# A decoder layer's merge gates: three products of rounded halves replaced by one plain float32 matmul

## The chip, the cores and the metric

The kernel runs as one program on one core of a Trainium2 chip. The metric is the device time of that core in microseconds (us), from one execution to the next. Five engines work side by side and meet at semaphores: TensorE (PE in the profile; its weight loads are PEld), VectorE (DVE), ScalarE (ACT), GpSimd (POOL) and SyncE (SP), which here only starts DMAs.

## The reference, cut to what matters

One layer with two token mixers (an SSD mixer and a gated linear attention, GLA), joined by per-channel gates, and after them a PEER mixer that fetches single-neuron experts from memory. 512 prompt tokens, 16 meta tokens in front of them and 8 sample tokens go through it; the model width is 1024. The change is in the third and fourth lines here:

```
xn = rmsnorm(x, norm1_w)
z, xbc, dt_raw, q, k, v, g, g_lr, merge = jnp.split(xn @ w_in, splits, axis=-1)
...
gate_ssd, gate_gla = jnp.split(jax.nn.sigmoid(merge), 2, axis=-1)
x = x + (gate_ssd * y_ssd + gate_gla * y_gla) @ w_out
```

`merge` is a projection of `xn` to 2048 channels, 1024 for each gate. `y_ssd = y @ w_ssd_out` (2048 to 1024) and `y_gla = o @ w_gla_out` (1024 to 1024) are made in the same stage. Inputs and outputs are float32.

## The kernel before, in words

The kernel is a row of stages, each a block of instruction streams, one for each engine, with a barrier between blocks: norm, SSD, GLA, gate, merge, out, PEER. Within a block the order on each engine is the order of the code, and semaphores are set and waited for by hand.

Weights stream through two ring buffers. `load_block` (line 114) starts the load of weight block b on SP's queue after block b-2 has been used, so one block loads while the other is read. In `stage_merge` a block is 128x5120 float32 (2560 KB) and holds, for one group j of 128 output channels, the weights of both gates (8 tiles of 128x128 each), of `w_ssd_out` (16 tiles) and of `w_gla_out` (8 tiles).

For each j of 8 TensorE makes four results of 128 channels by 520 tokens (512 prompt, 8 sample), in the order of the list `PARTS`: the SSD output from `yT` (16 tiles deep), the GLA output from `oT` (8 deep), then the two gates from `xnT` (8 deep). Each result is made in two halves of 260 columns, each in a PSUM bank of its own. The two outputs are plain float32 matmuls (line 1185). The gates are made otherwise: VectorE rounds the weights and the activations to float32r (`w_hi`, `x_hi`), takes what the rounding left (`w_lo`, `x_lo`, lines 1216 to 1223), and TensorE adds three products of these halves (lines 1192 to 1194), 24 matmuls for a half of a gate.

ScalarE takes the sigmoid of each half of a gate (line 1205), VectorE multiplies it into the output (line 1230), adds the two terms into `mixT` (line 1232), and then splits the weights of block j+1. At the start of the stage it also splits the eight tiles of `xnT`. TensorE's gates of block j wait for `x_split` and for `w_split`; its next use of a PSUM bank waits for the reader of the bank (`sig_done`, `out_done`). `stage_out` then multiplies `mixT` by `w_out`, adds the residual and normalises; the PEER stage follows.

Of the kernel before, what the change touches and what calls it, by code (L numbers as in the profile page):

```python
# [26 lines left out]
F32R = mybir.dt.float32r  # L27
# [4 lines left out]
P = 128  # L32
D = 1024
KD = D // P
SEQ, NMETA, NSAMP = 512, 16, 8
# [4 lines left out]
COLS = S0 + NSAMP  # L40
HALF = COLS // 2
TOK = SEQ + NSAMP
# [19 lines left out]
def tile_cols(c):  # L62
# [7 lines left out]
FIRST = {kind: next(i for i, x in enumerate(BLOCKS) if x[0] == kind)  # L70
         for kind in ("ssd", "gla", "z", "g", "merge", "out")}
# [34 lines left out]
def load_block(sp, k, b):  # L106

    if b >= len(BLOCKS):
        return
    kind, i = BLOCKS[b]  # L110
    if b >= 2:
        sp.wait_ge(*k.block_used[b - 2])
    src = k.dram["w"][kind][i]
    sp.dma_start(k.ring[b % 2][:, 0:src.shape[1]], src).then_inc(k.block_here[b % 2], 16)


def wait_block(pe, k, b):
    pe.wait_ge(k.block_here[b % 2], 16 * (b // 2 + 1))
# [1024 lines left out]

def stage_merge(nc, k):

    KY = GROUPS * GW // P  # L1150

    PARTS = [(2, 2 * KD, KY, k.yT, 0), (3, 2 * KD + KY, KD, k.oT, 0), (0, 0, KD, None, 0), (1, KD, KD, None, 0)]
    with ExitStack() as ctx:
        sb = lambda n, s, d=F32: ctx.enter_context(nc.sbuf_tensor("m_" + n, s, d, side="right"))
        sem = lambda n: k.sem("m_" + n)
        sig = sb("sig", [P, 2, TOK])
        term = sb("term", [P, TOK])
        x_hi, x_lo = sb("x_hi", [P, KD, TOK], F32R), sb("x_lo", [P, KD, TOK], F32R)
        w_hi, w_lo = sb("w_hi", [P, 2, KD * P], F32R), sb("w_lo", [P, 2, KD * P], F32R)

        ready, sig_done, out_done, x_split, w_split = map(sem, ("ready", "sig_done", "out_done", "x_split", "w_split"))
        k.block_used.update({FIRST["merge"] + j: (ready, 8 * (j + 1)) for j in range(KD)})
        ps = k.ps
        block = ctx.enter_context(nc.Block())

        @block.sync
        def _(sp):
            for b in range(FIRST["merge"], FIRST["out"]):
                load_block(sp, k, b + 2)

        @block.tensor
        def _(pe):
            for j in range(KD):
                b = FIRST["merge"] + j
                wait_block(pe, k, b)
                w = k.ring[b % 2][:, 0:(3 * KD + KY) * P].rearrange("p (k c) -> p k c", c=P)
                for i, k0, n_k, src, at in PARTS:
                    for half, cols in enumerate(TOK_HALVES):
                        out = ps[2 * i + half][:, 0:TOK // 2]
                        if j >= 1:  # L1180

                            pe.wait_ge(sig_done if i < 2 else out_done, 4 * (j - 1) + 2 * (i % 2) + half + 1)
                        if src is not None:
                            for kt in range(n_k):
                                last = nc.tensor.matmul(out, w[:, k0 + kt, :], src[:, kt, at + cols.start:at + cols.stop],  # L1185
                                                        start=kt == 0, stop=kt == n_k - 1)
                        else:
                            pe.wait_ge(x_split, KD)
                            pe.wait_ge(w_split, 2 * j + i + 1)
                            for kt in range(n_k):  # L1190
                                at_w = slice(kt * P, (kt + 1) * P)
                                nc.tensor.matmul(out, w_hi[:, i, at_w], x_hi[:, kt, cols], start=kt == 0, stop=False)  # L1192
                                nc.tensor.matmul(out, w_lo[:, i, at_w], x_hi[:, kt, cols], start=False, stop=False)  # L1193
                                last = nc.tensor.matmul(out, w_hi[:, i, at_w], x_lo[:, kt, cols], start=False, stop=kt == n_k - 1)  # L1194
                        last.then_inc(ready, 1)

        @block.scalar
        def _(act):
            for j in range(KD):
                for i in range(2):  # L1200
                    for half, cols in enumerate(TOK_HALVES):
                        act.wait_ge(ready, 8 * j + 4 + 2 * i + half + 1)
                        if j >= 1:
                            act.wait_ge(out_done, 4 * (j - 1) + 2 * i + half + 1)
                        nc.scalar.activation(sig[:, i, cols], ps[2 * i + half][:, 0:TOK // 2], ACT.Sigmoid).then_inc(sig_done, 1)  # L1205

        @block.vector
        def _(dve):
            def split_weights(j):
                b = FIRST["merge"] + j  # L1210
                wait_block(dve, k, b)
                for i in range(2):
                    src = k.ring[b % 2][:, i * KD * P:(i + 1) * KD * P]
                    if j >= 1:
                        dve.wait_ge(ready, 8 * (j - 1) + 4 + 2 * i + 2)
                    k.vlink(dve, nc.vector.tensor_copy(w_hi[:, i, :], src))
                    nc.vector.tensor_tensor(w_lo[:, i, :], src, w_hi[:, i, :], ALU.subtract).then_inc(w_split, 1)

            split_weights(0)
            for kt in range(KD):  # L1220
                src = k.xnT[:, kt, NMETA:COLS]
                k.vlink(dve, nc.vector.tensor_copy(x_hi[:, kt, :], src))
                nc.vector.tensor_tensor(x_lo[:, kt, :], src, x_hi[:, kt, :], ALU.subtract).then_inc(x_split, 1)
            for j in range(KD):
                for i in range(2):
                    for half, cols in enumerate(TOK_HALVES):
                        dve.wait_ge(ready, 8 * j + 2 * i + half + 1)
                        dve.wait_ge(sig_done, 4 * j + 2 * i + half + 1)
                        dst = k.mixT[:, j, cols] if i == 0 else term[:, cols]
                        nc.vector.tensor_tensor(dst, ps[4 + 2 * i + half][:, 0:TOK // 2], sig[:, i, cols], ALU.mult).then_inc(out_done, 1)  # L1230
                dve.wait_ge(out_done, 4 * j + 4)
                nc.vector.tensor_tensor(k.mixT[:, j, :], k.mixT[:, j, :], term[:, :], ALU.add)
                if j + 1 < KD:
                    split_weights(j + 1)


def stage_out(nc, k):
# [568 lines left out]
def build(nc, ins, outs):  # L1806
    with ExitStack() as ctx:
# [55 lines left out]
        top.close()  # L1863
        k.mixT = base.enter_context(nc.sbuf_tensor("mixT", [P, KD, TOK], F32, side="left"))
        stage_merge(nc, k)
        mid.close()
        late = ExitStack()
# [106 lines left out]
```

## Time and profile before

| | |
|---|---|
| time, median of 3 runs | 2924.95 us (2919.48 to 2931.11) |
| span of the profiled execution | 2923.6 us |
| TensorE matmul, busy in the span | 2430.2 us (83%) |
| VectorE, busy in the span | 1531.2 us (52%) |
| ScalarE, busy in the span | 476.7 us (16%) |
| GpSimd, busy in the span | 667.3 us (23%) |
| merge stage, first matmul to the last sigmoid | 947.15 to 1209.28 us |

The profile shows one execution. It gives the span from the first to the last instruction and no other time for that execution; the span is 1.35 us under the median of the runs. A row of the timeline has the start, the duration, the engine, the line of the kernel and the operation with its output and inputs; equal instructions in a row are merged, with their count behind an x. The duration of merged rows reaches from the first start to the last end. Matmuls overlap in the pipeline, so that the time from one start to the next (the pitch) can be much shorter than the duration of one.

### The profile page before, as it was taken

How to read it: one execution, taken by the hardware profiler on the slowest of the kernel's cores; microseconds unless marked ns; L12 is line 12 of the kernel's file. 1: busy time of each engine (PE TensorE's matmuls, PEld its weight loads, DVE VectorE, ACT ScalarE, POOL GpSimd, SP SyncE). 2: the span in 40 equal slices, each digit the busy share in tenths (PEclk: the TensorE clock that was granted, in tenths of full speed). 3: DMA queues.
4: the chain of work that ended last, by engine and by line, in shares of the span. 5: the costliest groups of instructions: out<-in, count | busy, mean ns of one | idle time of the engine just before them, and what ended most of it. 6: DMA issues, size and time to landing. Idle time of an engine off the chain costs nothing.

```text
span 2923.6 us, 27129 instructions
## 1 busy us (share of the span) xinstructions
PE 2430.2 (83%) x7891; PEld 1344.2 (46%) x7910; DVE 1531.2 (52%) x3776; ACT 476.7 (16%) x1166; POOL 667.3 (23%) x636
## 2 busy tenths in 40 slices
PE   6899988998999999998998788777767777667776
PEld 5766745663344999656555222223222222222222
DVE  2455561222123211126666675777767777677765
ACT  2323422111220000021111111110101111011111
POOL 0110110211000000002333332333333433333342
PEclk8999988997999999999999986998998988899988
DMA  4120121111111111317998987999989999799996
GB/s 167 44 105 22 69 112 59 60 60 76 58 58 72 73 72 73 137 60 296 367 367 333 358 284 248 369 390 359 373 326 364 386 367 361 308 393 355 371 369 245
DMA packets 95354, 655.15 MB, mean 224 GB/s; under 512 B 15025, under 2 KB 16753, under 8 KB 23458
## 3 DMA queue, kind: packets, MB, share of 16 engines
q0 software_dynamic: 75008, 545.29, 48.0%
q1 hardware_dynamic: 20258, 108.71, 9.7%
q8 instruction: 51, 0.84, 0.1%
q14 instruction: 37, 0.30, 0.0%
HBM read 635.19 MB, written 18.71 MB: 224 GB/s over the span
## 4 chain that ended last, share of the span: by engine, by line
PE 16%; DMA 15%; DVE 11%; issue 9%; POOL 2%; DVEq 1%; ACT 0%; POOLq 0%; ACTq 0%
DMA p_rows<-in_experts,p_lot 15%; PE bank L1770 12%; DVE p_rows L1574 3%; PE bank L1748 3%; DVE p_diag L1566 2%; POOL p_rows L1477 2%; DVE p_pick L1544 1%; PE bank L1757 1%; DVE p_hot L1538 1%; DVE p_hot L1542 1%; DVE p_crest L1527 0%; DVE p_bv L1528 0%; DVE p_bp L1530 0%; DVE p_bv L1525 0%; DVEq L1566 0%
## 5 line engine op out<-in xcount | busy, mean ns | idle before, releaser
L1770 PE MATMUL bank<-p_rows,p_diag 128*128 128x512 f32 (+1 forms) x2112 | 1094.4, 674 | 373.2 <-DVE p_diag L1566 372.9
L1477 POOL DMA_INDIRECT p_rows<-in_experts,p_lot x528 | 571.3, 1082 | 1630.2 <-PE bank L1770 925.3
L1770 PEld LDWEIGHTS bank<-p_rows,p_diag 128*128 128x128 f32 (+1 forms) x2112 | 425.5, 208 | 1031.3 <-issue 517.8
L1574 DVE CUSTOM_DVE_ANT_0 p_rows<-p_rows,p_hn_cur 128x1024 f32<-128x1024 f32 (+1 forms) x528 | 635.6, 1223 | 304.5 <-DMA p_rows<-in_experts,p_lot 284.0
L1693 ACT ACTIVATE p_gel<-p_hid 128x2 f32<-128x2 f32 (+1 forms) x264 | 53.5, 203 | 1202.2 <-DVE p_hid L1574 1202.2
L1046 PE MATMUL bank<-ring,xnT 128*128 128x512 f32 (+1 forms) x480 | 210.6, 597 | 2.5 <-PEq L688 2.5
L1566 DVE TENSOR_SCALAR p_diag<-ident,p_gel,p_gates 128x128 f32<-128x128 f32 x512 | 151.1, 342 | 5.4 <-ACT p_gel L1693 4.9
L1046 PEld LDWEIGHTS bank<-ring,xnT 128*128 128x128 f32 (+1 forms) x480 | 80.7, 171 | 125.3 <-issue 125.2
L582 DVE SCALAR_TENSOR_TENSOR s_cv<-s_raw,s_cw,s_cv 128x528 f32<-128x528 f32 x72 | 59.1, 821 | 131.4 <-ACT s_cv L536 129.7
L1748 PE MATMUL bank<-hnT,query_w 128*128 128x260 f32 x512 | 116.2, 387 | 2.0 <-ACT p_ssc_head L1677 1.5
L1185 PE MATMUL bank<-yT,ring 128*128 128x260 f32 x512 | 115.3, 386 | 0.5 <-PEq L1009 0.5
L1748 PEld LDWEIGHTS bank<-hnT,query_w 128*128 128x128 f32 x512 | 98.3, 192 | 22.3 <-issue 7.5
L1185 PEld LDWEIGHTS bank<-yT,ring 128*128 128x128 f32 x512 | 97.8, 192 | 15.6 <-issue 0.6
L416 PE MATMUL bank<-xnT,ring 128*128 128x268 f32 x368 | 94.7, 414 | 1.0 <-PEq L124 1.0
L1230 DVE TENSOR_TENSOR mixT<-bank,m_sig 128x260 f32<-128x260 f32 x16 | 6.9, 429 | 166.7 <-ACT m_sig L1205 166.7
L421 PE MATMUL bank<-xnT,ring 128*128 128x268 f32 x368 | 86.9, 389 | 0.0
L416 PEld LDWEIGHTS bank<-xnT,ring 128*128 128x128 f32 x368 | 74.4, 206 | 16.4 <-issue 1.7
L421 PEld LDWEIGHTS bank<-xnT,ring 128*128 128x128 f32 x368 | 69.9, 190 | 13.2
L1693 ACT ACT_TABLE_LOAD x58 | 74.4, 1283 | 3.2 <-issue 0.5
L1192 PE MATMUL bank<-m_x_hi,m_w_hi 128*128 128x260 f32 x256 | 73.8, 288 | 0.0
L1193 PE MATMUL bank<-m_x_hi,m_w_lo 128*128 128x260 f32 x256 | 72.3, 282 | 0.0
L1194 PE MATMUL bank<-m_x_lo,m_w_hi 128*128 128x260 f32 x256 | 72.3, 282 | 0.0
(357 smaller groups left out, 2512.5 us busy)
## 6 DMA issues: line engine op xcount, KB each, us to landing
ring<-in_w_merge SPq DMA_DIRECT2D x8, 2560.0 KB, 9.3
ring<-in_w_ssd SPq DMA_DIRECT2D x4, 3072.0 KB, 13.0
p_rows<-in_experts,p_lot POOLq DMA_INDIRECT x528, 8.4
s_sst<-in_state_ssd SPq DMA_DIRECT2D x4, 2048.0 KB, 7.7
o_sssd<-s_sst SPq DMA_DIRECT2D x16, 512.0 KB, 2.6
ring<-in_w_gla SPq DMA_DIRECT2D x4, 2048.0 KB, 11.0
ring<-in_w_z SPq DMA_DIRECT2D x4, 2048.0 KB, 8.2
query_w<-in_w_query SPq DMA_DIRECT2D x8, 1024.0 KB, 7.5
```

Source lines behind the costliest of these rows:

```text
L416: nc.tensor.matmul(ps[MAIN[n % 2]][:, 0:HALF], wt, k.xnT[:, kt, HALVES[0]], start=kt == 0, stop=kt == KD - 1)
L421: last = nc.tensor.matmul(ps[REST][:, 0:HALF], wt, k.xnT[:, kt, HALVES[1]], start=kt == 0, stop=kt == KD - 1)
L1046: last = nc.tensor.matmul(ps[n % BANKS][0:rows[c], :], k.xnT[:, kt, cols(c)], w[:, kt, :], start=kt == 0, stop=kt == KD - 1)
L1185: last = nc.tensor.matmul(out, w[:, k0 + kt, :], src[:, kt, at + cols.start:at + cols.stop], start=kt == 0, stop=kt == n_k - 1)
L1192: nc.tensor.matmul(out, w_hi[:, i, at_w], x_hi[:, kt, cols], start=kt == 0, stop=False)
L1193: nc.tensor.matmul(out, w_lo[:, i, at_w], x_hi[:, kt, cols], start=False, stop=False)
L1477: nc.gpsimd.indirect_dma_start(rows[0:m, s % RING, :], None, k.dram["experts"], bass.IndirectOffsetOnAxis(lot[0:m, s // LOT, s % LOT:s % L ...
L1566: nc.vector.tensor_scalar(diag[0:m, s % DIAGS, 0:width], ident, gel[0:m, s:s + 1], gate(s), ALU.mult, ALU.mult).then_inc(diag_done, 1)
L1574: nc.vector.tensor_tensor_reduce(out=u, in0=u, in1=hn, scale=1.0, scalar=0.0, op0=ALU.mult, op1=ALU.add, accum_out=hid[0:m, s:s + 1]).then ...
L1693: nc.scalar.activation(gel[0:m, s], hid[0:m, s], ACT.Gelu).then_inc(gelu_done, 1)
L1748: last = nc.tensor.matmul(ps[bank][:, 0:cols.stop - cols.start], w[:, kt, s * P:(s + 1) * P], k.hnT[:, kt, cols], start=kt == 0, stop=kt = ...
L1770: last = nc.tensor.matmul(ps[b][0:width, :], diag[0:m, s % DIAGS, 0:width], rows[0:m, s % RING, D + half * 512:D + half * 512 + 512], star ...
```

## The change

The gates read `xnT` and the weights in the ring directly, as plain float32 matmuls, with the same line as the two outputs. The four split buffers, VectorE's splitting, the semaphores `x_split` and `w_split` and the waits on them go. VectorE now also waits for the end of its own last addition in each block (`vlink`). Nothing is changed in other stages.

```diff
-    PARTS = [(2, 2 * KD, KY, k.yT, 0), (3, 2 * KD + KY, KD, k.oT, 0), (0, 0, KD, None, 0), (1, KD, KD, None, 0)]
+    PARTS = [(2, 2 * KD, KY, k.yT, 0), (3, 2 * KD + KY, KD, k.oT, 0), (0, 0, KD, k.xnT, NMETA), (1, KD, KD, k.xnT, NMETA)]
...
-        x_hi, x_lo = sb("x_hi", [P, KD, TOK], F32R), sb("x_lo", [P, KD, TOK], F32R)
-        w_hi, w_lo = sb("w_hi", [P, 2, KD * P], F32R), sb("w_lo", [P, 2, KD * P], F32R)
-
-        ready, sig_done, out_done, x_split, w_split = map(sem, ("ready", "sig_done", "out_done", "x_split", "w_split"))
+        ready, sig_done, out_done = map(sem, ("ready", "sig_done", "out_done"))
...
-                        if src is not None:
-                            for kt in range(n_k):
-                                last = nc.tensor.matmul(out, w[:, k0 + kt, :], src[:, kt, at + cols.start:at + cols.stop],
-                                                        start=kt == 0, stop=kt == n_k - 1)
-                        else:
-                            pe.wait_ge(x_split, KD)
-                            pe.wait_ge(w_split, 2 * j + i + 1)
-                            for kt in range(n_k):
-                                at_w = slice(kt * P, (kt + 1) * P)
-                                nc.tensor.matmul(out, w_hi[:, i, at_w], x_hi[:, kt, cols], start=kt == 0, stop=False)
-                                nc.tensor.matmul(out, w_lo[:, i, at_w], x_hi[:, kt, cols], start=False, stop=False)
-                                last = nc.tensor.matmul(out, w_hi[:, i, at_w], x_lo[:, kt, cols], start=False, stop=kt == n_k - 1)
+                        for kt in range(n_k):
+                            last = nc.tensor.matmul(out, w[:, k0 + kt, :], src[:, kt, at + cols.start:at + cols.stop],
+                                                    start=kt == 0, stop=kt == n_k - 1)
...
-            split_weights(0)
-            for kt in range(KD):
-                src = k.xnT[:, kt, NMETA:COLS]
-                k.vlink(dve, nc.vector.tensor_copy(x_hi[:, kt, :], src))
-                nc.vector.tensor_tensor(x_lo[:, kt, :], src, x_hi[:, kt, :], ALU.subtract).then_inc(x_split, 1)
...
-                nc.vector.tensor_tensor(k.mixT[:, j, :], k.mixT[:, j, :], term[:, :], ALU.add)
-                if j + 1 < KD:
-                    split_weights(j + 1)
+                k.vlink(dve, nc.vector.tensor_tensor(k.mixT[:, j, :], k.mixT[:, j, :], term[:, :], ALU.add))
```

On TensorE, at the start of the merge stage before, the outputs of the first block are followed by single matmuls that take turns among the three lines of the split products (`m_x_hi` and the like are the split buffers):

```order
L1185 MATMUL bank<-yT,ring 128x260 x32
L1185 MATMUL bank<-oT,ring 128x260 x16
L1192 MATMUL bank<-m_x_hi,m_w_hi 128x260
L1193 MATMUL bank<-m_x_hi,m_w_lo 128x260
L1194 MATMUL bank<-m_x_lo,m_w_hi 128x260
```

At the same place now:

```order
L1175 MATMUL bank<-yT,ring 128x260 x32
L1175 MATMUL bank<-oT,ring 128x260 x16
L1175 MATMUL bank<-xnT,ring 128x260 x32
L1175 MATMUL bank<-yT,ring 128x260 x32
```

Of a block's matmuls 96 split products (four halves of 24) become 32 plain ones; those of the outputs stay where they were.

On VectorE, in the middle of the merge stage before, the additions of one block are followed by the splitting of the next block's weights:

```order
L1230 TENSOR_TENSOR mixT<-bank,m_sig 128x260 x2
L1230 TENSOR_TENSOR m_term<-bank,m_sig 128x260 x2
L1232 TENSOR_TENSOR mixT<-mixT,m_term 128x520
L1216 CAST m_w_hi<-ring 128x1024
L1217 TENSOR_TENSOR m_w_lo<-ring,m_w_hi 128x1024
L1216 CAST m_w_hi<-ring 128x1024
L1217 TENSOR_TENSOR m_w_lo<-ring,m_w_hi 128x1024
```

At the same place now:

```order
L1197 TENSOR_TENSOR mixT<-bank,m_sig 128x260 x2
L1197 TENSOR_TENSOR m_term<-bank,m_sig 128x260 x2
L1199 TENSOR_TENSOR mixT<-mixT,m_term 128x520
L1197 TENSOR_TENSOR mixT<-bank,m_sig 128x260 x2
```

The four split instructions are gone, and the multiplications of the next block follow at once.

## Rows read from the trace of the kernel before

**Rows 1.** The waits of the merge stage, 947 to 1212 us.

```profile
engine line waited for: us in total, times, longest us
ACT m_sig L1205 <- PE bank L1194: 248.9, 32, 24.6
DVE mixT L1230 <- ACT m_sig L1205: 166.7, 16, 19.0
...
PE bank L1296 <- PEq L1153: 2.0, 1, 2.0
...
PE bank L1185 <- PEq L1009: 0.5, 1, 0.5
```

**Rows 2.** Windows: the merge stage from its first sigmoid to its last.

```profile
core 0: us, PE busy (x) PEld busy (x) DVE busy (x) ACT busy (x) POOL busy (x), PEclk, DMA share, GB/s
973.04:1209.28 236.24, 236.21 (x1416) 216.39 (x1414) 43.80 (x66) 12.00 (x31) 0.00 (x0) 1.00 0.20 76
```

**Rows 3.** The timeline of ScalarE: sigmoids of two blocks, and the last one.

```profile
1005.62 0.39 ACT L1205 ACTIVATE m_sig<-bank 128x260 f32<-128x260 f32 x1 [23.54 <-PE bank L1194]
1008.48 0.39 ACT L1205 ACTIVATE m_sig<-bank 128x260 f32<-128x260 f32 x1 [2.47 <-PE bank L1194]
...
1014.21 0.39 ACT L1205 ACTIVATE m_sig<-bank 128x260 f32<-128x260 f32 x1 [2.47 <-PE bank L1194]
1038.13 0.39 ACT L1205 ACTIVATE m_sig<-bank 128x260 f32<-128x260 f32 x1 [23.54 <-PE bank L1194]
...
1209.28 0.39 ACT L1205 ACTIVATE m_sig<-bank 128x260 f32<-128x260 f32 x1 [2.47 <-PE bank L1194]
```

**Rows 4.** Line 1185 and line 1192: records, durations in ns (min/median/max), first and last start.

```profile
L1185 PE MATMUL bank<-yT,ring x512: 381/382/641, 947.2 to 1190.4; 128*128 128x260 f32 x171
```

```profile
L1192 PE MATMUL bank<-m_x_hi,m_w_hi x256: 278/282/473, 969.8 to 1208.7; 128*128 128x260 f32 x128
```

**Rows 5.** The timeline of TensorE in the second block.

```profile
981.50 14.19 PE L1185 MATMUL bank<-yT,ring 128*128 128x260 f32 x64
995.52 7.18 PE L1185 MATMUL bank<-oT,ring 128*128 128x260 f32 x32
1002.34 0.47 PE L1192 MATMUL bank<-m_x_hi,m_w_hi 128*128 128x260 f32 x1
1002.65 0.28 PE L1193 MATMUL bank<-m_x_hi,m_w_lo 128*128 128x260 f32 x1
1002.77 0.28 PE L1194 MATMUL bank<-m_x_lo,m_w_hi 128*128 128x260 f32 x1
1002.89 0.28 PE L1192 MATMUL bank<-m_x_hi,m_w_hi 128*128 128x260 f32 x1
```

**Rows 6.** The timeline of TensorE in two other stages: plain float32 from `xnT`, and 260 columns.

```profile
161.95 3.78 PE L416 MATMUL bank<-xnT,ring 128*128 128x268 f32 x16
165.56 3.78 PE L421 MATMUL bank<-xnT,ring 128*128 128x268 f32 x16
```

```profile
1328.25 14.26 PE L1748 MATMUL bank<-hnT,query_w 128*128 128x260 f32 x64 [1.50 <-ACT p_ssc_head L1677]
```

**Rows 7.** The timeline of VectorE: splitting, first and second block (first and last shown).

```profile
947.15 0.69 DVE L1216 CAST m_w_hi<-ring 128x1024 fp32r<-128x1024 f32 x1 [0.32 <-PEq L1009]
...
958.87 0.70 DVE L1223 TENSOR_TENSOR m_x_lo<-xnT,m_x_hi 128x520 fp32r<-128x520 f32 x1
```

```profile
985.85 1.23 DVE L1217 TENSOR_TENSOR m_w_lo<-ring,m_w_hi 128x1024 fp32r<-128x1024 f32 x1
```

**Rows 8.** DMA issues of the ring: count, KB each, us to landing.

```profile
ring<-in_w_merge SPq DMA_DIRECT2D x8, 2560.0 KB, 9.3
```

**Rows 9.** The timeline where the out stage begins (SPq is SyncE's queue).

```profile
1210.23 0.70 DVE L1232 TENSOR_TENSOR mixT<-mixT,m_term 128x520 f32<-128x520 f32 x1
1211.19 1.94 SPq L1262 DMA_DIRECT2D q_x<-in_x_all  x4
...
1211.24 4.96 PE L1296 MATMUL bank<-ring,mixT 128*128 128x512 f32 x11 [2.00 <-PEq L1153]
```

**Rows 10.** The page's costliest groups: busy us, mean ns of one, idle before.

```profile
L1185 PE MATMUL bank<-yT,ring 128*128 128x260 f32 x512 | 115.3, 386 | 0.5 <-PEq L1009 0.5
...
L1192 PE MATMUL bank<-m_x_hi,m_w_hi 128*128 128x260 f32 x256 | 73.8, 288 | 0.0
L1193 PE MATMUL bank<-m_x_hi,m_w_lo 128*128 128x260 f32 x256 | 72.3, 282 | 0.0
L1194 PE MATMUL bank<-m_x_lo,m_w_hi 128*128 128x260 f32 x256 | 72.3, 282 | 0.0
```

**Rows 11.** Windows at the start of the merge stage.

```profile
947.00:950.00 3.00, 2.85 (x8) 2.34 (x9) 2.78 (x4) 1.28 (x1) 0.00 (x0) 0.62 0.03 5
```

More of the change, by code:

```diff
@@ L1208, in _ @@
         def _(dve):
[L1209 to L1217, printed above, removed]
-            split_weights(0)
-            for kt in range(KD):
-                src = k.xnT[:, kt, NMETA:COLS]
-                k.vlink(dve, nc.vector.tensor_copy(x_hi[:, kt, :], src))
-                nc.vector.tensor_tensor(x_lo[:, kt, :], src, x_hi[:, kt, :], ALU.subtract).then_inc(x_split, 1)
             for j in range(KD):
```

## The prediction

> **What bounds the kernel now.** The change touches one stage, so I read that stage and not the page's shares. First the waits [rows 1]: ScalarE and VectorE wait for TensorE nearly all the time, and TensorE waits only at the stage's two ends. Then the windows [rows 2]: from the first sigmoid to the last TensorE is busy in 236.21 of 236.24 us, at a granted clock of 1.00 (the 2.4 GHz level), while VectorE works 43.80 us. TensorE bounds the stage, and what its own instructions take is the stage's time. Then the sigmoids, which give TensorE's rhythm without a modelled end: each starts when a half of a gate is complete [rows 3]. Two halves follow each other by 1008.48 - 1005.62 = 2.86 us, and one block follows the other by 1038.13 - 1005.62 = 32.51 us.
>
> **The cost of a plain matmul.** The code issues 8 blocks x 2 halves x 16 tiles = 256 matmuls from `yT`, and the trace has 512 records of them [rows 4]: a plain float32 matmul is two records. A split product is one: 8 blocks x 2 gates x 2 halves x 8 tiles = 256 issued from line 1192, 256 recorded. What counts is the pitch. 64 records of `yT` start at 981.50 and the next kind starts at 995.52 [rows 5]: 14.02 / 64 = 0.2191 us each, 0.438 us a matmul. Split products start 0.12 us apart (1002.65, 1002.77, 1002.89); more exactly 2.86 / 24 = 0.119 us, 0.358 us for the three that stand in for one matmul. The block agrees: 96 plain records x 0.2191 = 21.03 us and 4 x 2.86 = 11.44 us give 32.47 us, against 32.51 from the sigmoids, so a change from one kind to the other costs next to nothing.
>
> Does a matmul from `xnT` cost the same? In the SSD stage 16 records from `xnT` and the ring, 268 columns wide, take 165.56 - 161.95 = 3.61 us, 0.2256 each [rows 6]. Scaled by 260/268 that is 0.2189. The 260-column matmuls of the PEER stage are the upper bound: 64 records in 14.26 us, the last lasting 0.38, so (14.26 - 0.38) / 63 = 0.2203. I take 0.2191, from the same stage, shape and ring.
>
> **The sum.**
> - TensorE, added: a half of a gate is now 8 matmuls, 16 records x 0.2191 = 3.506 us, instead of 2.86 us; 0.646 us more. There are 8 blocks x 4 halves = 32: **+20.7 us**. By the two bounds of the pitch it is +20.6 (0.2189) and +21.3 us (0.2203); if the 0.04 us a block that the check above leaves over belongs to the changes of kind and goes, it is 0.3 us less. I carry +20.5 us, with 20 and 21.5 as ends.
> - VectorE, removed: the splitting of the first block runs from 947.15 to 959.6 us, and TensorE comes to the gates only at 969.7, 22.6 us after the stage's start; in the second block it ends at 987.1 and the gates begin at 1002.34 [rows 5, 7]. It lies beside the two outputs with 10 and 15 us to spare, so its end gives nothing. Its reads of the ring don't slow TensorE either: the records of `yT`, which run beside the splitting of block two, have a pitch of 0.2191, and those of `oT`, which run alone, (7.18 - 0.38) / 31 = 0.2194 [rows 5]. Value 0, ends -0.1 and 0.
> - The waits for the split were met before TensorE reached them; nothing is late in their place. The added wait for VectorE's own addition has only the next block's multiplication behind it, more than 20 us later; at the last block the barrier waits for that addition anyway. At most 0.1 us.
> - Ring loads: one takes 9.3 us [rows 8] and has a block of 32.5 us, now 35, to land in. SP starts each when a block is used, so all move with TensorE. Value 0.
> - The tail: after the last sigmoid come VectorE's multiplication and addition, the barrier, the loads of the out stage and its first matmul at 1211.24 [rows 9]. That chain is unchanged and moves as a whole. Nothing of the out or PEER stage starts ahead of the barrier, except the ring's loads of `w_out`, which also wait for merge blocks. So the later stages have no slack in which to take up the 20.5 us; they pass it on in full.
>
> The profiled span was 2923.6 us, 1.35 under the median of 2924.95; the span goes to 2944.1 and the time to 2924.95 + 20.5 = **2945.5 us**, 0.70% slower.
>
> **One rule weighed.** The products' pitch of 0.119 us against 0.438 us for a plain matmul is a ratio of 3.67 [rows 3, 5]. The Trainium skill, FP8 and Floating Point Precision, TensorE Precision Notes, says that a true float32 matmul is four passes through the array, while the reduced precision reads float32 truncated and so is one. By that a block's gates would grow from 11.44 us to 11.44 x 4 / 3 = 15.25, and the sum would be +30.5 us instead of +20.5. The trace agrees that plain costs more than three products, but not that it costs four: its rows decide, and the page's figure is rival 3.
>
> **Rivals.**
> 1. Faster: three products cost their recorded durations, 3 x 0.282 = 0.846 us, and a plain matmul 2 x 0.382 = 0.764 us [rows 4]. Place: TensorE in the gates. Price: 256 x 0.082 = -21 us, 2904 us. The page's busy column points the same way and further: 73.8 + 72.3 + 72.3 = 218.4 us for the products against 115.3 us for 512 plain records [rows 10]. It decides if a product's pitch is over 0.438 / 3 = 0.146 us. Against it: 24 products end every 2.86 us, which 24 x 0.282 = 6.8 us would not allow; the column counts time twice where lines take turns.
> 2. No change: the added time is taken up further on, or the gates are not on the path. 2925 us. For it: the chip's longest stage is bound by gathers, not by this stage. Against it: the barrier [rows 9], and TensorE without a gap [rows 2].
> 3. Slower by more: a plain matmul of the gates costs four times a product's pitch. 4 x 0.119 = 0.477 us a matmul, 0.119 more than now, x 256 = +30.5 us, 2955.5 us. (This is the rule that the Trainium skill states, above.) For it: a product pays something of its own beside its columns, and a pass of a plain matmul in a gate may pay it too. Against it: all plain rows, with `xnT` too, have 0.438 to 0.441 [rows 5, 6].
> 4. The clock falls in the longer run of plain matmuls. At the stage's start, after a stretch of short transposes, the granted clock is 0.62 over 3 us [rows 11]. If all 512 gate records ran at 1.2 GHz, it would be 512 x 0.219 = 112 us more. Against it: 1.00 through the whole stage, of which plain records already make up 21 us in every block [rows 2].
>
> **How the numbers follow.** Forecast 0.84, rival 1 0.03, rival 2 0.08, rival 3 0.04, rival 4 0.01. A difference of 0.5% (14.6 us) is about what can be told from no change here; the runs of before spread from -5.5 to +6.2 us around their median. The forecast's own range is 20 to 21.5 us with 6 us of that spread on either side, 2939 to 2952. I stretch it up to rival 3's time and two microseconds down towards rival 2: 2937 to 2955 us. Rival 2 and a small share of the forecast's spread (0.03 of 0.84) are within 0.5%: faster 0.03, same 0.11, slower 0.86.
>
> **What would show it.** Sigmoids 3.5 us apart within a block, and blocks 35.1 us apart; TensorE still without a gap between them, at a clock of 1.00; 512 records from `xnT` at a pitch of 0.219; VectorE's work in the stage down to its multiplications and additions; the out stage's first matmul at about 1231.7 us. Sigmoids 2.2 us apart or less would make rival 1 right; 3.8 us, rival 3. If the out stage starts 20 us later and the span does not end 20 us later, rival 2 is right and the step wrong that the later stages pass the time on.

## The result and the profile after

The changed kernel takes 2939.80 us (median of 18 runs, 2923.68 to 2947.93) against 2928.82 us for the kernel before, timed beside it (18 runs, 2918.72 to 2943.47). The ratio is 1.004, with a 95% interval from 1.0022 to 1.0058: slower, by 11.0 us where 20.5 were forecast. The profiled execution had a span of 2946.1 us and a time of 2947.93, the longest of the 18.

The sigmoids of the changed kernel, as in [rows 3] (second block, the first of the third, and the last of the stage):

```profile
1009.50 0.39 ACT L1187 ACTIVATE m_sig<-bank 128x260 f32<-128x260 f32 x1 [24.16 <-PE bank L1175]
1013.01 0.39 ACT L1187 ACTIVATE m_sig<-bank 128x260 f32<-128x260 f32 x1 [3.12 <-PE bank L1175]
...
1020.02 0.39 ACT L1187 ACTIVATE m_sig<-bank 128x260 f32<-128x260 f32 x1 [3.12 <-PE bank L1175]
1044.57 0.39 ACT L1187 ACTIVATE m_sig<-bank 128x260 f32<-128x260 f32 x1 [24.16 <-PE bank L1175]
...
1230.42 0.39 ACT L1187 ACTIVATE m_sig<-bank 128x260 f32<-128x260 f32 x1 [3.12 <-PE bank L1175]
```

Halves are now 3.51 us apart (2.86 before) and blocks 1044.57 - 1009.50 = 35.07 us (32.51 before). TensorE in the second block, as in [rows 5]:

```profile
984.75 14.19 PE L1175 MATMUL bank<-yT,ring 128*128 128x260 f32 x64
998.78 7.18 PE L1175 MATMUL bank<-oT,ring 128*128 128x260 f32 x32
1005.79 14.19 PE L1175 MATMUL bank<-xnT,ring 128*128 128x260 f32 x64
1019.82 1.48 PE L1175 MATMUL bank<-yT,ring 128*128 128x260 f32 x6
```

The 64 records from `xnT` take 1019.82 - 1005.79 = 14.03 us, 0.2192 each, the same as those from `yT`. The windows from the first sigmoid to the last, as in [rows 2], the costliest group as in [rows 10], and the start of the out stage as in [rows 9]:

```profile
974.43:1230.42 255.99, 255.95 (x1168) 221.54 (x1166) 18.18 (x38) 12.02 (x32) 0.00 (x0) 1.00 0.19 70
```

```profile
L1175 PE MATMUL bank<-xnT,ring 128*128 128x260 f32 x512 | 113.5, 382 | 0.0
```

```profile
1231.37 0.70 DVE L1199 TENSOR_TENSOR mixT<-mixT,m_term 128x520 f32<-128x520 f32 x1
1232.56 1.82 SPq L1227 DMA_DIRECT2D q_x<-in_x_all  x4
...
1232.62 3.67 PE L1261 MATMUL bank<-ring,mixT 128*128 128x512 f32 x8 [2.23 <-PEq L1148]
```

TensorE is busy without a gap at a granted clock of 1.00; VectorE's work between the first sigmoid and the last fell from 43.80 to 18.18 us, and nothing in the stage became faster by it. ScalarE loads its table at the stage's start, before and now:

```profile
947.12 1.28 ACT L1205 ACT_TABLE_LOAD   x1 [8.40 <-PEq L1009]
```

```profile
947.89 1.28 ACT L1187 ACT_TABLE_LOAD   x1 [8.40 <-PEq L1009]
```

From there to the last sigmoid it is 1230.42 - 947.89 = 282.53 us, against 1209.28 - 947.12 = 262.16: 20.4 us more. The page's busy column fell meanwhile, from 218.4 us for the products to 113.5 us for what replaced them.

So the stage did what was forecast, to 0.1 us, and in this one execution the whole span grew by 22.5 us. Over many runs only about half of the 20.4 us is left. That is what the experiments are about.

### The profile page after: what moved, and what is told of

Read it like the earlier page. It is cut to its first block, busy times and chain, and to the rows that moved or that the text cites. A ratio compares the mean times of both kernels' runs of the same rounds, so it can differ in the third digit from the quotient of the medians.

```text
span 2946.1 us, 26531 instructions
## 1 busy us (share of the span) xinstructions
PE 2461.0 (84%) x7635; PEld 1353.4 (46%) x7654; DVE 1492.1 (51%) x3728; ACT 477.1 (16%) x1166; POOL 674.1 (23%) x636
## 4 chain that ended last, share of the span: by engine, by line
PE 16%; DMA 15%; DVE 12%; issue 9%; POOL 2%; DVEq 1%; ACT 0%; POOLq 0%; ACTq 0%
DMA p_rows<-in_experts,p_lot 15%; PE bank L1735 12%; DVE p_rows L1539 3%; PE bank L1713 3%; POOL p_rows L1442 2%; DVE p_diag L1531 2%; PE bank L1722 1%; DVE p_pick L1509 1%; DVE p_hot L1503 1%; DVE p_hot L1507 1%; DVE p_crest L1492 0%; DVE p_bv L1493 0%; DVE p_bp L1495 0%; DVE p_bv L1490 0%; DVEq L1531 0%
## 5 line engine op out<-in xcount | busy, mean ns | idle before, releaser
L1442 POOL DMA_INDIRECT p_rows<-in_experts,p_lot x528 | 578.1, 1095 | 1646.6 <-PE bank L1735 916.2
L1175 PE MATMUL bank<-xnT,ring 128*128 128x260 f32 x512 | 113.5, 382 | 0.0
L1175 PEld LDWEIGHTS bank<-xnT,ring 128*128 128x128 f32 x512 | 97.3, 190 | 14.9
L416 PEld LDWEIGHTS bank<-xnT,ring 128*128 128x128 f32 x368 | 74.8, 207 | 16.6 <-issue 1.7
L421 PEld LDWEIGHTS bank<-xnT,ring 128*128 128x128 f32 x368 | 69.9, 190 | 13.2
L1261 PE MATMUL bank<-ring,mixT 128*128 128x512 f32 (+1 forms) x160 | 69.7, 593 | 2.2 <-PEq L1148 2.2
## 6 DMA issues: line engine op xcount, KB each, us to landing
ring<-in_w_gla SPq DMA_DIRECT2D x4, 2048.0 KB, 11.7
```

The source lines that it names most:

```text
L416: nc.tensor.matmul(ps[MAIN[n % 2]][:, 0:HALF], wt, k.xnT[:, kt, HALVES[0]], start=kt == 0, stop=kt == KD - 1)
L421: last = nc.tensor.matmul(ps[REST][:, 0:HALF], wt, k.xnT[:, kt, HALVES[1]], start=kt == 0, stop=kt == KD - 1)
L1261: last = nc.tensor.matmul(ps[n % BANKS][0:rows[c], :], k.mixT[:, kt, mix_cols(c)], w[:, kt, :], start=kt == 0, stop=kt == KD - 1)
L1442: nc.gpsimd.indirect_dma_start(rows[0:m, s % RING, :], None, k.dram["experts"], bass.IndirectOffsetOnAxis(lot[0:m, s // LOT, s % LOT:s % L ...
```

## The experiments

The theories, as the expectations name them: A, the later stages pass an added time on in full. B, they take up a fixed share of any delay. C, the code without the splits is faster somewhere else. D, the PEER stage of the kernel before is longer than that of any changed program. E, the PEER stage is shorter when it starts some 20 us later. F, it is shorter when TensorE's program is another.

**The changed kernel again** (twice, to narrow the interval).

> The changed kernel once more, beside its rivals. Its trace has the merge stage 20.4 us longer, as predicted, yet the medians of 18 runs differ by 11 us only. Theory A (the later stages pass the added time on in full, and the 18 runs of each kernel fell apart by chance): +20.5 us against before. Theory B (the stages behind the merge take up part of any delay): +11 us. Theory C (the code without the splits is faster by some 9 us somewhere else): +11 us.

> The changed kernel a third time, to narrow the interval, on the same chip as the two others of this call. So far it is 9.6 us over before, by the means of 30 and 47 runs. Theory A: the mean drifts up towards +20.5 us. Theories B and D: it stays at 8 to 13 us.

Measured: ratios 1.0024 (0.9999 to 1.005) and 1.0048 (1.0029 to 1.0068). With all its 42 runs the mean is 2939.6 us; the kernel before has 2928.6 us over all its 113 runs on these chips, so the change costs 11.0 us with a standard error of 1.4. The forecast's 20.5 is outside of that; A in its strict form falls for the changed kernel.

**The same delay in the old program.**

```diff
                         if src is not None:
+                            for kt in range(6 if src is k.oT and half == 0 else 0):
+                                nc.tensor.matmul(out, w[:, k0 + kt, :], src[:, kt, at + cols.start:at + cols.stop],
+                                                 start=kt == 0, stop=kt == 5)
```

> The kernel before, with its split products and VectorE's splitting, and in each of the 8 blocks 6 more plain matmuls from oT ahead of the true ones (they are overwritten): 48 matmuls x 0.438 us = 21.0 us more on TensorE in the merge stage, nothing else changed. Theory A: +21 us in the total. Theory B: about +11 us. Theory C: +21 us.

> filler_delay once more (48 matmuls of 0.438 us ahead of the true ones of oT, 21 us), to tell whether the old program, merely delayed, loses part of the delay like the changed one (+11.1 us, mean of 42 runs, standard error 1.5, for a delay of some 20.5 us). So far it is +13.1 us (12 runs, standard error 2.6). If a delay of this size is taken up in part whatever makes it: +10 to +14 us again. If a mere delay is passed on in full, and the first 12 runs were low by chance: +18 to +22 us.

Measured: ratios 1.005 (1.0029 to 1.0071) and 1.0054 (1.0031 to 1.0077); over both, 24 runs, +15.8 us (standard error 1.6). The second set, against the runs of the kernel before that were timed beside it, gave +17.7 us (standard error 2.9), between its two expectations and nearest to the upper one. In the trace the 12 extra records stand ahead of the 32 true ones, 0.219 us each (1000.09 - 997.46 = 2.63 us a block):

```profile
997.46 2.79 PE L1185 MATMUL bank<-oT,ring 128*128 128x260 f32 x12
```

So a mere delay of 21 us, with all splits in place, is also short by some 5 us in the total; C doesn't explain that. The changed kernel's total grew by 4.8 us less still (15.8 - 11.0, standard error 1.9); whether that is chance or a part left to C is open.

**One product alone.**

```diff
-                                nc.tensor.matmul(out, w_hi[:, i, at_w], x_hi[:, kt, cols], start=kt == 0, stop=False)
-                                nc.tensor.matmul(out, w_lo[:, i, at_w], x_hi[:, kt, cols], start=False, stop=False)
-                                last = nc.tensor.matmul(out, w_hi[:, i, at_w], x_lo[:, kt, cols], start=False, stop=kt == n_k - 1)
+                                last = nc.tensor.matmul(out, w_hi[:, i, at_w], x_hi[:, kt, cols], start=kt == 0, stop=kt == n_k - 1)
```

> The kernel before, with the first of the three split products alone; the two that make up for the rounding are left out, VectorE still splits. A half of a gate falls from 24 to 8 records: 32 halves x 16 x 0.1194 us = 61 us less on TensorE if a product's cost is its pitch; if it were its recorded duration (0.282 us), 144 us less. Theories A and C: -61 us in the total. Theory B: a part of it, -33 us if the share is the same as for the change.

Measured: -64.5 us (standard error 4.5), ratio 0.9767 (0.9733 to 0.9802). The sigmoids show why:

```profile
995.93 0.39 ACT L1203 ACTIVATE m_sig<-bank 128x260 f32<-128x260 f32 x1 [21.62 <-PE bank L1192]
996.89 0.39 ACT L1203 ACTIVATE m_sig<-bank 128x260 f32<-128x260 f32 x1 [0.57 <-DVE mixT L1228]
997.85 0.39 ACT L1203 ACTIVATE m_sig<-bank 128x260 f32<-128x260 f32 x1 [0.57 <-PE bank L1192]
...
1020.81 0.39 ACT L1203 ACTIVATE m_sig<-bank 128x260 f32<-128x260 f32 x1 [21.62 <-PE bank L1192]
```

A half with 8 products takes 0.96 us, 0.12 each, also where the wait ends with TensorE (997.85 - 996.89), and a block takes 24.88 us. A product costs its pitch, not its duration, and a large gain in this stage reaches the total in full. That speaks against B.

**Plain matmuls, VectorE's splitting kept.** Edit: the plain loop of the changed kernel for all four results, with the waits on `x_split` and `w_split` and VectorE's code left as before.

> Plain matmuls in the gates as in the changed kernel, but VectorE goes on splitting into its buffers and TensorE goes on waiting for it; nothing reads the split halves. Theory A: +20.5 us, VectorE's work is free. Theory B: +11 us, as the changed kernel. Theory C: +20.5 us if the gain elsewhere comes from VectorE's instructions, +11 us if from TensorE's.

Measured: +13.6 us (standard error 2.9), ratio 1.0043 (1.0017 to 1.0068). Its merge stage has the rhythm of the changed kernel, and the 64 plain records from `xnT` take 14.03 us here too (1020.51 - 1006.48), with VectorE as busy as before (43.80 us):

```profile
1006.48 14.19 PE L1187 MATMUL bank<-xnT,ring 128*128 128x260 f32 x64
1020.51 1.70 PE L1187 MATMUL bank<-yT,ring 128*128 128x260 f32 x7
```

```profile
974.00:1230.00 256.00, 256.00 (x1169) 221.93 (x1169) 43.80 (x66) 12.01 (x31) 0.00 (x0) 1.00 0.19 70
```

VectorE's 40 us of splitting were free, and taking them away brought nothing in the stage: shown.

**Both kernels without the PEER stage.** Edit: in place of the last stage two DMAs copy the residual stream to the outputs.

> The kernel before without its last stage (PEER): the two token outputs are copied from the residual stream as it stands after the out stage. The span should end some 5 us after the out stage, at about 1295 us. Paired with no_peer_after.

> The changed kernel without its last stage (PEER), in the same way. Theories A and B: 20.5 us over no_peer_before, since the difference up to the out stage is TensorE's alone and nothing ahead of the PEER stage takes it up. If part of the added time is already lost ahead of the PEER stage, less: 11 us if all of what is missing is lost there.

Measured, 4 runs each: 1298.46 us (1297.69 to 1300.74) and 1319.87 us (1319.54 to 1320.26). The difference of the medians is 21.4 us and the runs of either scatter by some 3 us at most. Up to the PEER stage everything is passed on; what is missing in the total is lost in the PEER stage, and the scatter of the full kernel's runs (standard deviation 7.5 us) arises there.

**Other delays and none.** Edits: the extra matmuls doubled; 48 memsets of one column on VectorE between its work in the merge stage; 46 more sigmoids on ScalarE ahead of the stage's last one; 48 matmuls of 8 columns ahead of TensorE's first transposes.

> The kernel before with 12 more plain matmuls from oT in each block instead of 6 (they are overwritten by the true ones): 96 x 0.438 us = 42.1 us more on TensorE. Up to the PEER stage 42 us later in every theory. Theory A (all is passed on): +42 us in the total. Theory B (a part of any delay is taken up, about 0.4 of it): +25 us. Theory D (the PEER stage of the kernel before is some 8 us longer than that of every changed program, whatever the delay): +34 us.

> The kernel before with 48 short memsets (128x1, into a scratch buffer that nothing reads) on VectorE where it waits in the merge stage, 6 in a block: no delay, but another program. Theories A and B: no difference (within 3 us). Theory D: some 8 us faster, since it too would have the shorter PEER stage.

> The kernel before, with TensorE's and VectorE's programs unchanged; ahead of the last sigmoid of the merge stage ScalarE repeats that sigmoid 46 times, each waiting for the one before, some 0.45 us each: the stage ends about 20.5 us later (its trace gives the exact delay), with TensorE idle meanwhile and at a low clock for its first matmuls after it. Theory A: the whole delay in the total, +20.5 to +23 us. Theory E (the last stage is some 8 us shorter when it starts about 20 us later, whatever delays it): +12 to +15 us. Theory F (it is shorter when TensorE's program is another): +20.5 to +23 us.

> The kernel before with 48 matmuls of 8 columns more on TensorE ahead of its first transposes, where it waits for the normalised input (into a bank that is free there). TensorE's program is longer by about as many records as in filler_delay, and the later stages start within 2 us of before. Theories A and E: no difference (within 3 us). Theory F: some 8 us faster.

The last was not neutral: its 48 short matmuls took 20.65 us, and the later stages start 17 us late. It counts as a delay near the kernel's start.

```profile
14.77 20.65 PE L262 MATMUL bank<-ident 128*128 128x8 f32 x96 [14.77 <-DMA eye<-in_c_eye]
```

In the one with ScalarE's delay the 46 sigmoids take 19.3 us and TensorE's first matmuls after the idle time run at a low clock (a mean of 0.67 over 1225 to 1240 us, of which TensorE is idle to 1230.95), so that the PEER stage starts 21.7 us later:

```profile
1209.67 19.29 ACT L1206 ACTIVATE m_sig<-bank 128x260 f32<-128x260 f32 x46 [2.46 <-PE bank L1194]
```

```profile
1225.00:1240.00 15.00, 9.05 (x17) 4.10 (x18) 1.13 (x2) 4.06 (x11) 0.00 (x0) 0.67 0.49 185
```

All runs together, against the mean of 2928.6 us before. The start of the PEER stage is that of the first load of `p_x_in` in the traces (1288.15 us before; where there are several traces, their mean), the total the difference of the means with its standard error. A start from one trace can be off by a microsecond or two: the three traces of the changed kernel start the stage 17.7 to 21.4 us later.

| kernel | runs | PEER stage starts later by | total |
|---|---|---|---|
| 48 memsets | 12 | 0.4 us | +0.4 (2.1) |
| matmuls at the start | 12 | 17.2 us | +15.8 (2.6) |
| changed kernel | 42 | 19.6 us (20.4 in the merge stage) | +11.0 (1.4) |
| extra matmuls | 24 | 21.7 us | +15.8 (1.6) |
| ScalarE's delay | 9 | 21.7 us | +19.0 (3.1) |
| plain, splits kept | 12 | 21.8 us | +13.6 (2.9) |
| extra matmuls doubled | 6 | 42.2 us | +38.5 (4.2) |
| one product alone | 6 | -61.3 us | -64.5 (4.5) |

D falls with the memsets (another program, no difference). B falls: the doubled delay would have arrived as 25 us. E is not borne out in the size of 8 us that it was given: the delays by ScalarE and at the start arrive as A has it, within their errors, and for the one at the start E, like F, would leave 9 us of 17.2 (measured 15.8, standard error 2.6). With ScalarE's delay alone E can't be ruled out, and F can't be told from chance. What stands: every delay arrived short of itself, the changed kernel's by 9 us (six of the standard errors of its total), the extra matmuls' by 6 us (over three), the others' by 1 to 8 us, in most of them not clear of their errors. One smaller rival is left untested: a shortfall of some 6 us behind every later start, whatever makes it and however long it is, lies within two standard errors of all six delayed kernels.

**Where in the PEER stage.** Windows of the whole stage, for three traces with about the same start (extra matmuls first set, changed, extra matmuls second set):

```profile
1308.37:2927.80 1619.43, 1234.18 (x2814) 545.81 (x2818) 1122.32 (x3084) 218.28 (x502) 581.44 (x528) 0.90 0.88 344
```

```profile
1309.52:2946.10 1636.58, 1254.64 (x2814) 552.38 (x2818) 1122.02 (x3084) 218.34 (x502) 578.13 (x528) 0.89 0.88 340
```

```profile
1311.32:2957.30 1645.98, 1250.82 (x2814) 553.35 (x2818) 1122.41 (x3084) 218.21 (x502) 577.29 (x528) 0.89 0.87 338
```

The first and the last are the same program with the same work, VectorE's busy time included, and differ by 26.6 us. What differs beside the time is TensorE's busy time and its granted clock; the lower transfer rate is the same bytes over a longer time. The stage of the kernel before, in its one trace:

```profile
1288.15:2923.60 1635.45, 1244.93 (x2814) 548.53 (x2818) 1123.34 (x3084) 218.30 (x502) 571.26 (x528) 0.90 0.88 341
```

So in the traces the changed kernel's stage is not the shorter one (1636.58 us here, 1639.43 and 1636.83 in its two others). The profiled executions of the changed kernel took 2944.51 to 2949.19 us, above its mean of 2939.6: that the stage is shorter on average follows from the times of many runs, and no trace shows it.

The stretch from the second load of `p_x_in` to the third, in which the sample tokens are finished, shows the clock best (matmuls at the start, then 48 memsets):

```profile
1613.85:1810.07 196.22, 158.22 (x279) 49.31 (x278) 130.97 (x361) 21.88 (x51) 70.19 (x67) 0.82 0.92 321
```

```profile
1600.55:1807.82 207.27, 166.38 (x280) 50.93 (x278) 131.36 (x361) 21.88 (x51) 71.89 (x67) 0.78 0.88 304
```

And the whole stage of the same two:

```profile
1305.40:2928.00 1622.60, 1229.50 (x2814) 543.04 (x2818) 1121.61 (x3084) 217.87 (x502) 574.35 (x528) 0.91 0.88 343
```

```profile
1288.50:2931.40 1642.90, 1261.51 (x2818) 556.28 (x2818) 1122.72 (x3084) 217.75 (x502) 575.11 (x528) 0.88 0.87 339
```

The second is 20.3 us longer, with TensorE busy for 32.0 us more and idle for 11.7 us less. In the two sets of extra matmuls above, 26.6 us apart, it was busy for 16.6 us more and idle for 9.9 us more. So TensorE's busy time grew with the stage in both pairs, its idle time in one only.

Over the 95 runs of the kernel before with a recorded clock, time and mean granted clock have a correlation of -0.81, at 16 us for 0.01 of clock. The changed kernel's 42 runs have a mean clock of 0.9200 (standard error 0.0005), those 95 runs 0.9172 (0.0004). Its 20.4 us more at full clock account for 0.0006 of that (an estimate, 20.4 x 0.08 / 2940); the other 0.0022 would go with 3.5 us. So a higher clock goes with what is given back, by that slope with 3.5 of some 9 us; this is a correlation. Whether a lower clock makes the stage longer, or single long waits lower the clock, no run was made to tell.

## Why the prediction was right, and where it was off

- The time of 2939.80 us lies in the stated range of 2937 to 2955 us, in part by luck. The sum started from 2924.95 us, the median of 3 runs; the 18 runs beside the changed kernel put the kernel before at 2928.82 us. From 2924.95 us the measured 11.0 us would have led to 2935.9 us, below the range.
- The cost of a plain matmul was right: 0.2192 us a record from `xnT` against 0.2191 taken, 3.51 us a half against 3.506. (The ratio to a product is 3.68 by the rows that the prediction names, where it has 3.67; nothing hangs on it.)
- The sum on TensorE was right: 20.4 us in the merge stage against +20.5 carried, a block of 35.07 us against 35.1.
- The value 0 for VectorE's splitting was right, shown by the kernel that keeps it and has the same rhythm.
- The tail was right: 21.4 us with the PEER stage taken out, so the out stage, its loads and the barrier pass the time on.
- Wrong was the step that "the later stages have no slack in which to take up the 20.5 us; they pass it on in full". For the out stage it holds, for the PEER stage only in part: 11.0 us (standard error 1.4) arrive. This is what rival 2 asked for, in half: the out stage started 21.4 us later, and the runs did not end that much later. I had argued from the barrier, which settles when the PEER stage begins, and took its length for constant. Its length is not constant: in eleven traces of one and the same work it is 1619 to 1646 us. Why it is shorter on average behind the changed merge stage stays open, as does whether the same amount is given back behind any later start.
- Rival 1 (a product costs its duration) is refuted by the kernel with one product: -64.5 us, where -144 would follow from durations.
- Rival 3 is refuted: a half takes 3.51 us, not 3.8. The rule of the Trainium skill, FP8 and Floating Point Precision, TensorE Precision Notes, is four passes for a true float32 matmul. Priced at a product's pitch a pass, it gave +30.5 us; in this trace a plain matmul costs 0.438 / 0.119 = 3.7 products, and the measurement decides. What failed is that price. The count stays open: four passes in 0.438 us would be 0.110 us each, less than the 0.119 us from one product to the next.
- Rival 4 is refuted: a granted clock of 1.00 through the stage.

## What to carry to other kernels

Price a matmul by the time from one start to the next in a stretch where TensorE never waits, or by the rhythm of whoever waits for it; the busy column said that the change halves the gates' time, and the pitch said that it grows by over a fifth. Three float32r products of rounded halves beat one plain float32 matmul here (0.358 against 0.438 us at 260 columns), as long as the splitting lies beside other work. And a cost that is exact in its own stage is not yet exact in the total: behind a later stage with scatter of its own a step of 20 us needs many runs to be measured, and here about half of it arrived.

## What was not expected of the hardware

A plain matmul of 8 columns is not cheap at a low clock. The 96 records of the kernel with matmuls at its start take 20.65 us, 0.215 us each, as much as records of 260 columns take in the merge stage. Their weight loads (durations in ns, min/median/max), and the windows ahead of them and with them:

```profile
L262 PEld LDWEIGHTS bank<-ident x96: 285/333/333, 14.8 to 35.0; 128*128 128x128 f32 x96
```

```profile
0.00:14.77 14.77, 0.00 (x0) 0.00 (x0) 0.00 (x0) 5.37 (x9) 0.19 (x4) 1.00 0.95 287
14.77:35.27 20.50, 20.50 (x96) 20.50 (x97) 2.51 (x7) 4.31 (x9) 0.00 (x0) 1.00 0.61 261
```

A load takes 333 ns instead of the 190 of the merge stage. PEld (third column) is busy in all of the window, so these matmuls wait for their weights. The 1.00 for the clock in that window says nothing: the view gives 1.00 also ahead of TensorE's first instruction, and this trace has no record of the clock before 39.98 us. What the clock does to such loads is seen in the kernel before, where one line (L277) loads 128x128 weights for matmuls of 32 columns at either level:

```profile
27.50:29.50 2.00, 2.00 (x18) 2.00 (x18) 0.15 (x1) 0.00 (x0) 0.00 (x0) 1.00 0.06 25
30.00:38.00 8.00, 8.00 (x39) 8.00 (x39) 0.00 (x0) 0.00 (x0) 0.00 (x0) 0.50 0.01 2
```

```profile
L277 PEld LDWEIGHTS bank<-n_wdt,xnT x18: 186/192/222, 27.5 to 29.4; 128*128 128x128 f32 x18
L277 PEld LDWEIGHTS bank<-n_wdt,xnT x39: 333/333/333, 29.7 to 37.8; 128*128 128x128 f32 x39
```

At a granted clock of 1.00 (2.4 GHz) a load lasts 192 ns and a record takes 0.11 us; at 0.50 (1.2 GHz) a load lasts 333 ns and a record takes 0.21 us. The matmuls at the start have the figures of the lower level, which is argued from these rows and not recorded. At the higher one a record with 32 columns costs half of one with 260.
